# The order of taps, weights and gates in a Mamba-2 group turn, on VectorE and ScalarE

### What is the reference?

```python
def ssd_inputs(xbc_raw, dtf_raw, dtb_raw, conv_w, conv_b, dt_bias_f, dt_bias_b):
    xbc = dwconv_silu(xbc_raw, conv_w, conv_b)
    xs, bm, cm = jnp.split(xbc, [SSD_D_INNER, SSD_D_INNER + SSD_GROUPS * SSD_STATE], axis=-1)
...
def ssd_chunked(x, dt, a, bm, cm, h0, need_y):
...
    cb = jnp.einsum('bclgn,bcsgn->bclsg', cc, bc)
    y = (jnp.einsum('bclsg,bclsgr,bcsgrp->bclgrp', cb, lmat, xc)
         + jnp.einsum('bclgn,bcgrpn,bclgr->bclgrp', cc, h_in, jnp.exp(cs)))
...
def ssd_output(yf, yb, xs, z, ssd_d, ssd_norm_g, w_ssd_o):
    y = (yf + yb + ssd_d[:, None] * xs).reshape(b, n, SSD_D_INNER)
    return rmsnorm(y * jax.nn.silu(z), ssd_norm_g) @ w_ssd_o
```

### What was edited?

In the first layer's branch (ny > 2), VectorE does `taps` of tile 3 before `weights(3)` and `silu` of tile 3 before `outputs(2)`; both stood behind `outputs(2)`. On ScalarE the tanh for the first z tile moves from ahead of `tanh_of(1 - p, 3)` to behind the rounding of the next group's slab 2 (`round_of_group(g + 1, 2)` or `round_of_gate(2)`); the two z tiles then follow one another, in a helper that replaces the three places. The instructions themselves, those of TensorE and GpSimd, and the second layer's order stay as they are.

```diff
+                def gates_of_z(p):
+                    for b in range(nz):
+                        gate_of_z(p, b)
+                    c.skip(dve_freed, nz)
...
                         tanh_of(1 - p, 2)
                         middle(g, 1 - p, 3)
                         decays(3)
-                        gate_of_z(1 - p, 0)
                     else:
...
                         round_of_group(g + 1, 2)
                     else:
                         round_of_gate(2)
-                    gate_of_z(1 - p, nz - 1)
-                    c.skip(dve_freed, nz)
+                    gates_of_z(1 - p)
...
                 round_of_group(1, 2)
-                for b in range(nz):
-                    gate_of_z(0, b)
-                c.skip(dve_freed, nz)
+                gates_of_z(0)
...
                         outputs(g, p, 1)
+                        if products:
+                            taps(nxt, 1 - p, 3)
                         weights(g, 3)
+                        if products:
+                            silu(1 - p, 3)
                         outputs(g, p, 2)
                         if products:
-                            taps(nxt, 1 - p, 3)
                             gate_of_z(1 - p, 0)
-                            silu(1 - p, 3)
                         outputs(g, p, 3)
                         if products:
                             gate_of_z(1 - p, 1)
```

### Where does the old version spend its time?

The page is one execution under the profiler, slowest core; times in us unless marked ns, Lnnn a source line. Parts: engine busy times, 40 slices in busy tenths (PEclk is TensorE's granted clock), DMA queues, the critical chain, the costliest instruction groups (busy, mean ns, idle before and its releaser), DMA issues.

```text
span 2737.7 us, 38965 instructions
## 1 busy us (share of the span) xinstructions
PE 2566.1 (94%) x15451; PEld 2196.3 (80%) x15451; DVE 1256.2 (46%) x2608; ACT 912.9 (33%) x1607; POOL 1595.4 (58%) x1414
## 2 busy tenths in 40 slices
PE   6989988998999999999998999989998999988998
PEld 5679987895687887888876788778867788888998
DVE  1544512135746888886224102120364788844211
ACT  2245534114533233334013102033353333344532
POOL 1007865770166567663783788755314687767875
PEclk9999999999999999999999999999998999999999
DMA  6456644226622221213422333323453333254564
GB/s 182 138 169 174 168 116 125 88 86 219 201 93 62 62 70 54 62 47 102 129 93 77 92 93 92 92 85 107 132 174 93 90 88 93 70 154 154 170 163 114
DMA packets 425810, 312.96 MB, mean 114 GB/s; under 512 B 12560, under 2 KB 423218, under 8 KB 424626
## 3 DMA queue, kind: packets, MB, share of 16 engines
q1 hardware_dynamic: 421744, 297.36, 36.8%
q10 hardware_dynamic: 3330, 12.98, 1.2%
q0 software_dynamic: 576, 0.43, 0.2%
HBM read 303.40 MB, written 7.34 MB: 114 GB/s over the span
## 4 chain that ended last, share of the span: by engine, by line
PE 74%; POOL 9%; DVE 8%; issue 4%; ACT 2%; DMA 1%; ACTq 0%; POOLq 0%; DVEq 0%; SPq 0%
PE PS L695 35%; PE PS L1032 9%; POOL rounded L2507 8%; PE PS L753 5%; PE PS L1039 4%; PE PS L718 3%; DVE big L2292 2%; PE PS L1072 2%; PE PS L1159 2%; PE PS L638 2%; PE PS L1093 1%; PE PS L1097 1%; PE PS L950 1%; PE PS L962 1%; PE PS L869 1%
## 5 line engine op out<-in xcount | busy, mean ns | idle before, releaser
L2507 POOL TENSOR_TENSOR rounded<-ring,rounded 128x512 fp32r<-128x512 f32 (+1 forms) x872 | 1115.5, 1312 | 740.4 <-ACT rounded L1294 481.2
L695 PE MATMUL PS<-rounded 128*128 128x256 f32 (+1 forms) x6864 | 1155.4, 330 | 29.1 <-DVE rounded L2444 8.1
L695 PEld LDWEIGHTS PS<-rounded 128*128 128x128 f32 x6864 | 1026.7, 192 | 154.3 <-issue 23.8
L2530 POOL TENSOR_TENSOR rounded<-ring,constants 128x512 fp32r<-128x512 f32 x216 | 227.6, 1085 | 290.9 <-PE PS L695 148.3
L1032 PE MATMUL PS<-rounded 128*128 128x512 f32 (+1 forms) x1536 | 356.2, 389 | 6.5 <-POOLq L2477 4.3
L1032 PEld LDWEIGHTS PS<-rounded 128*128 128x128 f32 x1536 | 278.8, 191 | 70.2 <-issue 9.8
L1294 ACT ACTIVATE rounded<-ring 128x2048 fp32r<-128x2048 f32 (+1 forms) x99 | 179.7, 1821 | 164.7 <-DMA ring<-in_w_mlp_dram 58.2
L2255 DVE SCALAR_TENSOR_TENSOR mid_a<-PS,V,mid_a 128x510 f32<-128x510 f32 (+3 forms) x256 | 182.1, 714 | 33.0 <-ACT mid_a L1600 25.4
L1039 PE MATMUL PS<-rounded 128*128 128x256 f32 x1152 | 150.7, 289 | 0.0
L1039 PEld LDWEIGHTS PS<-rounded 128*128 128x128 f32 x1152 | 142.7, 191 | 4.5 <-issue 3.3
L2292 DVE SCALAR_TENSOR_TENSOR big<-big,by_head 128x128 f32<-128x128 f32 x192 | 135.3, 763 | 19.7 <-POOL big L2618 19.4
(11 more groups left out here) (241 smaller groups left out, 3139.8 us busy)
## 6 DMA issues: line engine op xcount, KB each, us to landing
ring<-in_w_mlp_dram SPq DMA_DIRECT2D x64, 1024.0 KB, 5.6
ring<-in_w_in_dram SPq DMA_DIRECT2D x56, 1024.0 KB, 5.3
ring<-in_ada_w_dram SPq DMA_DIRECT2D x48, 1024.0 KB, 5.2
ring<-in_w_in_dram SPq DMA_DIRECT2D x81, 512.0 KB, 4.0
ring<-in_w_up_dram SPq DMA_DIRECT2D x44, 512.0 KB, 5.2
ring<-in_w_ssd_o_dram SPq DMA_DIRECT2D x16, 1024.0 KB, 5.8
ring<-in_w_out_dram SPq DMA_DIRECT2D x12, 1024.0 KB, 5.1
ring<-in_w_down_dram SPq DMA_DIRECT2D x16, 704.0 KB, 4.8
```

The lines of the kernel that those rows point to most:

```text
L695: mm = pe.matmul(PS[:, b, 0:cols], w[:, k, m * P:(m + 1) * P], x(half * kt + k), start=(half == 0 and k == 0 and n_pass == 0), stop=(half ...
L2507: ins = pool.tensor_tensor(lo[:, r], raw[:, r], hi[:, r], ALU.subtract)
L2530: ins = pool.tensor_tensor(hi[:, r], raw[:, r], ones[:, 0:1].broadcast_to([P, 512]), ALU.mult)
```

### What were the times without the change?

| | |
|---|---|
| time, median of 3 runs | 2739.47 us (2729.95 to 2740.04) |
| the profiled execution | 2739.47 us, span 2737.7 us |
| mean granted TensorE clock | 0.969 |
| TensorE matmul, busy | 2566.1 us (94%) |
| VectorE, busy | 1256.2 us (46%) |
| ScalarE, busy | 912.9 us (33%) |
| GpSimd, busy | 1595.4 us (58%) |
| chain that ended last | TensorE 74%, GpSimd 9%, VectorE 8% |

### Did it help?

Slower: a run takes 1.1% more time than it did.

| | before | after |
|---|---|---|
| time, median | 2734.71 us (4 runs, 2729.43 to 2740.04) | 2764.65 us (4 runs, 2763.35 to 2766.43) |
| profiled execution, span | 2737.7 us | 2757.7 us |
| TensorE matmul, busy | 2566.1 us (94%) | 2568.8 us (93%) |
| TensorE, share of the chain that ended last | 74% | 68% |
| VectorE, share of that chain | 8% | 14% |

The kernel became slower by 29.9 us, a ratio of 1.011 with a 95% interval of 1.0083 to 1.0137. That is outside the predicted range, on the slow side.

The account below looks back on a forecast made before the run. TensorE was taken to bound the first layer's eight group turns. Two us a turn in seven turns, 14 us, less 1.3 us won, made about 12 us: 2751 us predicted, between 2740 and 2763.

Parts of the forecast that it names:

- The place and the mechanism: First layer's turns: chunk(3) on TensorE needs chunk(2)'s y, which VectorE makes in outputs(2), now behind four taps and the silu.
- What can be won: TensorE's single wait for the last y of a turn: at most 1.3 us, as its matmuls keep number and order.
- The wait, put at 2.0 us: At chunk(3), in each of seven turns: 1.7 us from VectorE's order plus 0.3 us of likely delay from GpSimd's subtraction.
- the moved taps and silu: VectorE, ahead of outputs(2): four taps of 3.10 us and the silu of 0.69 us add 3.8 us.
- the slack: Before chunk(3): outputs(2) was over at 1060.19 and chunk(3) started at 1061.04, so 0.85 us comes off the delay.
- the idle time: VectorE waited 0.53 us before outputs(2); counted as 0.5 us off the delay.
- the shorter time for the matrix of the fourth chunk: VectorE's weights, 3.31 us, run later, after most of GpSimd's segment products, and shrink by perhaps 0.7 us.
- GpSimd's subtraction for the next slab: Comes about 6 us sooner; outputs(2)'s final multiply may then take 1.47 us, counted as 0.3 us of likely delay.
- A turn's price, put at the wait alone: Seven turns with products: two us a turn, 14 us, with TensorE running without a gap from there, nothing caught up.
- The sum itself: Whole kernel: 14 us for seven turns less 1.3 us won, taken as about 12 us, giving 2751 us.
- The rival of the prediction, no loss at 2740 us: At outputs(2): weights at full speed, subtraction kept clear, under 1 us a turn left and hidden; no separate chance given.

### Why was the prediction wrong?

The main cause of the 29.9 us is that TensorE stands still for 2.8 us in each of seven turns of the first layer, ahead of the fourth output chunk, because VectorE finishes the y of the third chunk late (some 20 us in all); and that its clock falls from 2.4 to 1.2 GHz for some microseconds at that wait in five of these turns (some 11 us). With that chunk moved behind 3.2 us of other matmuls, and VectorE and ScalarE in the changed order, there was no such wait, the clock stayed at its full level in all seven turns, and the kernel took 2740.59 us, 5 us over the 2735.1 us of the kernel before and not 30.

- **The place and the mechanism: right.** The prediction put the price at the fourth chunk, whose start needs the third chunk's y, behind the four taps and the silu of the next group's tile 3. The trace after has that wait, seven times, 19.6 us in all. With VectorE's order put back and ScalarE's kept, there was no such wait and the time was 2739.47 us, a ratio of 1.0011 to before, within the noise.
- **What can be won: right.** The prediction allowed at most the 1.3 us for which TensorE waited for the last y, behind the seventh turn; that wait is gone. The 725 us that follow the seven turns are 725 us again.
- **The wait, put at 2.0 us: too small, it was 2.8.** Of its terms (the moved taps and silu, the slack, the idle time, the shorter time for the matrix of the fourth chunk) all but one held within 0.2 us. The one that did not is GpSimd's subtraction for the next slab, which ScalarE's earlier rounding starts sooner: put at 0.3 us, it cost 1.3. In six turns it took 0.9 us on the final multiply (1.36 against 0.42 us) and 0.4 us on the silu (1.07 against 0.68 us); in the last turn it took 1.05 us on the matrix of the fourth chunk (3.74 against 2.69 us). With the slab rounded later, multiply and silu went back to 0.42 and 0.68 us, the wait to 1.5 us, and the kernel to 2751.41 us. The multiply's part was to be had from a row that had been read: 1.47 us for the same multiply beside that subtraction, 1.05 us over its 0.42 us, of which less than a third was counted. The silu's part was not counted.
- **A turn's price, put at the wait alone: the step that failed most.** The prediction's sum took seven waits at a steady clock. In the trace after, the 24 matmuls behind the wait took 3.22 us at a granted clock of 1.00 in one turn and 4.71 us in the next, where the clock went to 0.50 1.5 us behind the wait's end; it fell in five of seven turns. With 2.4 us of unused matmuls put into the wait, it fell in none, six turns took 55.6 us each instead of 55.5 to 58.6 us, and the kernel took 2759.76 us although it did more, 21 us over before instead of 30, with intervals that overlap. From the turns: the standstill costs 55.6 - 52.5 = 3.1 us in six turns and 50.1 - 48.6 = 1.5 us in the last (its 1.3 us are won there), 20 us; the falls cost 3.0 + 2.7 + 1.4 + 1.4 + 2.7 = 11 us in the profiled execution. The sum, 31 us, is near the measured 30, but its size for the falls rests on one execution, and it sets the turns against turns without a fall: the profiled execution before had one in its first turn, which took 4.6 us more than the others, and against that execution the seven turns are 26.7 us longer.
- **The sum itself.** Seven turns of 2.0 us less 1.3 are 12.7 us, not 12, and were added to 2739.47 us, where the kernel before, with one run more, has a median of 2734.71. So the rise was missed by more than the time: 12 us forecast and 29.9 measured.
- **The rival of the prediction, no loss at 2740 us: wrong.** It needed the subtraction to keep clear of the third y and under 1 us a turn to be left. With the subtraction kept clear, 1.5 us a turn remained, and 2751 us. That this is also the forecast time is chance: the forecast came to it with a wait of 2.0 us and no fall, that kernel with 1.5 us and two falls.

The Trainium skill, on the page "SBUF — State Buffer", section "Who interferes with whom", says that a VectorE instruction with two SBUF inputs contends with a GpSimd instruction that reads SBUF, and that one with at most one SBUF input, outside the two-port modes, does not. The trace agrees: the multiply and the silu, with two SBUF inputs, stretched by 0.9 and 0.4 us, while the taps, which read one operand from PSUM, took 3.10 us with GpSimd at work beside them, and 3.10 us before, when it stood idle.

The Trainium skill, on the page "TensorE: Matmul & The Clock Gate", section "HAM oscillation — how this bites in real kernels", describes a kernel whose clock drops in each wait, so that each burst of matmuls behind it starts slow. The trace agrees in kind: the clock was at 0.50 behind five of the seven waits of 2.8 us, in three of them it fell inside the wait, and the 24 matmuls there took 1.5 to 1.9 us longer. Behind the other two it stayed at 1.00.

### What carries over to other kernels?

On an engine that works its list in order, moving work forward delays all that it passes: look for the one passed result that the bottleneck engine takes next, and set the length of the moved work against that result's slack, here 0.9 us against 4 us. Price a new standstill of TensorE twice, as the wait and as what a lower clock takes from the matmuls behind it; here the second was about a third of the loss, by the turns of the profiled executions. When a third engine's work moves with the change, read from the rows what its neighbour's instructions take beside it, and count that in full: here a slab rounded 6 us sooner cost nothing clear of the noise alone, and 1.3 us a turn where it met the late instructions.

### What did the runs show of the hardware that was not expected?

TensorE's clock fell to half behind waits as short as 1.43 us in an otherwise busy stretch: behind two of seven waits (1.43 and 1.49 us) with the slab rounded later, behind five of seven of about 2.8 us after the change, and behind none when matmuls filled all but 0.5 us. The length of the wait alone did not decide it: waits of 1.78 us and, twice, of 2.8 us passed without a fall, and a wait of 2.27 us in the first turn had one before the change and none when the fourth chunk was moved behind other matmuls. After the change each fall cost 1.4 to 3.0 us of its turn. The same final multiply, 128x256 with two SBUF inputs, took 0.42 us alone, and 0.69 to 1.47 us beside GpSimd's subtraction; the 0.69 us came with the taps alone moved, and why it was less there is not shown.
